# A two-layer streaming encoder: the bias of the second pointwise product is moved from TensorE into the norm and the residual stream

### Which function is being tuned?

```python
def conv_module(h, ..., w_pw2, b_pw2):
    ...
    z = jax.nn.silu(layer_norm(z, ln_g, ln_b))
    return z @ w_pw2 + b_pw2, up[:, T:]

# in the trunk, for each layer
x = x + g1[:, None, :] * y                       # y = z @ w_pw2 + b_pw2 in layer 0
h = modulate(rms_norm(x, p['norm_ffn'][i]), sh2, sc2)
x = x + g2[:, None, :] * swiglu(h, p['w_gu'][i], p['w_down'][i])
```

### Which lines change?

The 33-row products go, with the two buffers, the load and the GpSimd instructions that prepared them. G1B, gate times bias for the three sequences, is made by VectorE for layer 0 too. X stays without it through the first norm: the squares take it as the bias of the activation (the last tile in three instructions, one for each sequence), the norm takes it as the scalar of a (X + G1B) * rstd, and the samples take it in one more VectorE addition each. GpSimd adds it to X itself, four chunks after each of the FFN blocks 2 to 5 of layer 0; the first residual addition of the FFN waits for that.

```diff
@@ make_plan
     add(("scale", 1, 0, 4, "nffn"))
-    add(("prep2",))
+    add(("g1b", 0))
     add(("lnstat",))
...
             add(("hk", t, k, wide))
...
-        add(("hbias", t, wide))
...
                 release(("gu", li, it[1]), ("guu", li, it[1], 2))
+                if li == 0 and it[1] < 6:
+                    for c in range(4 * it[1] - 8, 4 * it[1] - 4):
+                        add(("xbias", 0, c))
@@ TensorE
                     for n in range(wide):
                         w = block(("pw2", n // 2))
-                        mm(PS[HEADB[n]][:, 0:TN[t]], w[:, k, 128 * (n % 2):128 * (n % 2) + 128], hv(k, 0, t), k == 0, False)
-                elif kind == "hbias":
-                    t, wide = a
-                    pe.wait_ge(*at("brow"))
-                    for n in range(wide):
-                        i = mm(PS[HEADB[n]][:, 0:TN[t]], BROW[0:33, 128 * n:128 * n + 128], ONER[0:33, 0:TN[t]], False, True)
-                    i.then_inc(*on(("hb", t)))
+                        i = mm(PS[HEADB[n]][:, 0:TN[t]], w[:, k, 128 * (n % 2):128 * (n % 2) + 128], hv(k, 0, t), k == 0, k == KC - 1)
+                    if k == KC - 1:
+                        i.then_inc(*on(("hb", t)))
...
                     if wname == "pw2":
                         for k in range(KC):
-                            mm(PS[bi][:, 0:TN[t]], w[:, k, m:m + 128], hv(k, 0, t), k == 0, False)
-                        i = mm(PS[bi][:, 0:TN[t]], BROW[0:33, 128 * n:128 * n + 128], ONER[0:33, 0:TN[t]], False, True)
+                            i = mm(PS[bi][:, 0:TN[t]], w[:, k, m:m + 128], hv(k, 0, t), k == 0, k == KC - 1)
@@ ScalarE
-                    act(cv3(SQ[g % NSQ][:, 0:CN[lay][t]], lay, t), xv(c, lay, t), AF.Square).then_inc(*on(("sq", g)))
+                    if nm == 1:
+                        i = act(SQ[g % NSQ][:, 0:384], xv(c, 0, t, True), AF.Square, bias=G1B[:, c, 0:1])
+                        if t == 2:
+                            for s in range(2):
+                                i = act(SQ[g % NSQ][:, 384 + 16 * s:400 + 16 * s], X[:, c, 1152 + 16 * s:1168 + 16 * s], AF.Square,
+                                        bias=G1B[:, c, 1 + s:2 + s])
+                    else:
+                        i = act(cv3(SQ[g % NSQ][:, 0:CN[lay][t]], lay, t), xv(c, lay, t), AF.Square)
+                    i.then_inc(*on(("sq", g)))
@@ VectorE
-                    tt(cv3(T1[:, c % 3, 0:n], lay, t), xv(c, lay, t, True), cv3(RSTD[:, t % 2, 0:n], lay, t),
-                       ALU.mult).then_inc(*on(("t1", nm, t, c)))
+                    if nm == 1:
+                        i = stt(T1[:, c % 3, 0:n], xv(c, 0, t, True), G1B[:, c, 0:1], RSTD[:, t % 2, 0:n], ALU.add, ALU.mult)
+                    else:
+                        i = tt(cv3(T1[:, c % 3, 0:n], lay, t), xv(c, lay, t, True), cv3(RSTD[:, t % 2, 0:n], lay, t), ALU.mult)
+                    i.then_inc(*on(("t1", nm, t, c)))
...
-                        i = tt(w, X[:, :, 1152 + 16 * s:1168 + 16 * s],
+                        xs = X[:, :, 1152 + 16 * s:1168 + 16 * s]
+                        if nm == 1:
+                            settle(tt(w, xs, G1B[:, :, 1 + s:2 + s].to_broadcast([128, KC, 16]), ALU.add))
+                            xs = w
+                        i = tt(w, xs,
                                RSTD[:, 0, 384 + 16 * s:400 + 16 * s].unsqueeze(1).to_broadcast([128, KC, 16]), ALU.mult)
...
-                    if li == 0 and G == 0 and n == 0:
+                    if li == 0 and G == 0:
                         d.wait_ge(*at("mod", 0, 5))
+                        d.wait_ge(*at("xb", 0, n))
@@ GpSimd
                 elif kind == "xbias":
-                    c, = a
+                    li, c = a
+                    if li == 0:
+                        g.wait_ge(*at("sq", 47))
+                        g.wait_ge(*at("smp", 1, 2, 1))
+                        g.wait_ge(*at("t1", 1, 2, KC - 1))
+                        g.wait_ge(*at("g1b", 0))
                     nc.gpsimd.tensor_scalar(out=X[:, c, 0:1152], in0=X[:, c, 0:1152], scalar1=G1B[:, c, 0:1], scalar2=None, op0=ALU.add)
                     for s in range(2):
                         xx = X[:, c, 1152 + 16 * s:1168 + 16 * s]
                         i = nc.gpsimd.tensor_scalar(out=xx, in0=xx, scalar1=G1B[:, c, 1 + s:2 + s], scalar2=None, op0=ALU.add)
```

More of the change, by code:

```diff
@@ L254, in norm_sq @@
     def norm_sq(nm, c, t, key):
-        add(("sq", nsq[0], NORM_LAY[nm], c, t, key))
+        add(("sq", nsq[0], nm, c, t, key))
         pend.append((nm, t, nsq[0]))
@@ L338, in make_plan @@
             bi = HEADB[n - wide]
-            add(("grp", "pw2", n, t, bi, True))
+            add(("grp", "pw2", n, t, bi))
             norm_flush(len(pend) - 1)
@@ L349, in make_plan, with proj_rest @@
         pump(g_, 40)
-    def proj_rest(wname, li, lay, nm, bl, xkey, bias):
+    def proj_rest(wname, li, lay, nm, bl, xkey):
         items = [(b, h, t) for b in bl[:-2] for h in range(2) for t in range(3)]
@@ L358, in proj_rest @@
             key = ("grp", wname, n, t)
-            add(("grp", wname, n, t, x % 4, bias))
+            add(("grp", wname, n, t, x % 4))
             if not any(it[0] == b for it in items[x + 1:]):
@@ L380, in proj_rest @@
         return last_tile(nm, key)
-    gen_in = proj_rest("pw2", 0, 0, 1, [4, 5, 6, 7], lambda n, t: ("xr", t, n // 4), True)
+    gen_in = proj_rest("pw2", 0, 0, 1, [4, 5, 6, 7], lambda n, t: ("xr", t, n // 4))
     def ffn(li, nm, gen_in):
@@ L483, in make_plan @@
     add(("alend", held[2]))
+    add(("g1b", 1))
     for s in range(nstep + 6):
@@ L517, in make_plan @@
         if s % 4 == 1 and s // 4 < KC:
-            add(("xbias", s // 4))
+            add(("xbias", 1, s // 4))
     for s in (2, 3):
@@ L522, in make_plan @@
     add(("scale", 3, 1, 4, "nffn"))
-    gen_in = proj_rest("wo", 1, 1, 3, list(range(8)), lambda n, t: ("xb", n), False)
+    gen_in = proj_rest("wo", 1, 1, 3, list(range(8)), lambda n, t: ("xb", 1, n))
     gen_in = ffn(1, 4, gen_in)
@@ L550, in build_program @@
     vecsT = dt_in("vecsT", (128, NVEC))
-    bpw2_d = dt_in("bpw2", (1, D))
     wcv = dt_in("wcv", (128, KC, 4 * NSLOT))
@@ L637, in build_program @@
         WS = carve(UBraw, 24000, (128, 2, KC, 16), F32)
-        BST = carve(UBraw, 0, (128, D), F32)
-        BROW = carve(UBraw, 8192, (128, D), BF16)
-        ONER = carve(UBraw, 12288, (128, 416), BF16)
         KT = SLOT3[:, 0:2 * NKT].rearrange("p (a b) -> p a b", b=NKT)
@@ L859, in pe_program @@
                 elif kind == "grp":
-                    wname, n, t, bi, bias = a
+                    wname, n, t, bi = a
                     pe.wait_ge(*at("w", wname, n // 2))
@@ L1059, in act_program @@
                     if k == 1:
+                        q.wait_ge(*at("g1b", 0))
                         q.wait_ge(*at("scale", 1))
@@ L1088, in act_program @@
                 elif kind == "sq":
-                    g, lay, c, t, key = a
+                    g, nm, c, t, key = a
+                    lay = NORM_LAY[nm]
                     q.wait_ge(*at(*key))
@@ L1441, in dve_program @@
                     d.wait_ge(*at(*a[0]))
-                    d.wait_ge(*at("mod", 1, 2))
-                    tt(G1B[:], MOD[:, 1, 32:48, :], VTs[:, VO["bo"]:VO["bo"] + 16].unsqueeze(2).to_broadcast([128, KC, 3]),
-                       ALU.mult).then_inc(*on(("g1b",)))
+                elif kind == "g1b":
+                    li, = a
+                    o = VO[("bpw2", "bo")[li]]
+                    d.wait_ge(*at("mod", li, 2))
+                    tt(G1B[:], MOD[:, li, 32:48, :], VTs[:, o:o + 16].unsqueeze(2).to_broadcast([128, KC, 3]),
+                       ALU.mult).then_inc(*on(("g1b", li)))
+                    d.wait_ge(*at("g1b", li))
                 elif kind == "s_bias":
@@ L1510, in pool_program @@
                     nc.gpsimd.dma_start(out=STB, in_=stU).then_inc(*on(("ld_stb",), None, 16))
[L1511 to L1519, removed]
                 elif kind == "nap":
@@ L1536, in pool_program @@
                         nc.gpsimd.dma_start(out=VS[:, s, 0, :, 0:64], in_=cv[s].rearrange("p (g c) -> p g c", c=64)).then_inc(*on(("cache",), None, 16))
-                elif kind == "alend":
-                    g.wait_ge(*at("g1b"))
+                elif kind == "g1b" and a[0] == 1:
+                    g.wait_ge(*at("g1b", 1))
                     g.wait_ge(*at(*hb_key(2, 2, KC - 1)))
@@ L1555, in pool_program @@
                         i = nc.gpsimd.tensor_scalar(out=xx, in0=xx, scalar1=G1B[:, c, 1 + s:2 + s], scalar2=None, op0=ALU.add)
-                    i.then_inc(*on(("xb", c)))
+                    i.then_inc(*on(("xb", li, c)))
         def sp_program():
@@ L1582, in sp_program @@
                     nc.sync.dma_start(out=ucT[128 * c:128 * c + 128, :], in_=UFs[:, c % 2, :]).then_inc(*on(("uf", c), f"uf{c % 2}", 16))
-                elif kind == "prep2":
-                    q.wait_ge(*at("cv", 15, 3))
```

(3 more changed lines are left out.)

### Where does the old version spend its time?

The page is one execution under the profiler, slowest core; times in us unless marked ns, Lnnn a source line. Parts: engine busy times, 40 slices in busy tenths (PEclk is TensorE's granted clock), DMA queues, the critical chain, the costliest instruction groups (busy, mean ns, idle before and its releaser), DMA issues.

```text
span 3232.2 us, 55884 instructions; the slowest of 8 cores (3214.7 to 3232.2 us)
## 1 busy us (share of the span) xinstructions
PE 3002.0 (93%) x21834; PEld 1805.9 (56%) x21834; DVE 1178.7 (36%) x2585; ACT 673.8 (21%) x1413; POOL 266.0 (8%) x438
## 2 busy tenths in 40 slices
PE   1299997999999999999999999999999999999997
PEld 0055554455555555555555556566666666666664
DVE  0443334533144122141321758935132323131417
ACT  1132223422000000000001568824100000000012
POOL 0000001001000000000000113401000000000000
PEclk9599998999999999999999999889999999999999
DMA  9956775544776677777774222233443544454443
GB/s 194 195 108 129 139 139 120 139 87 90 125 124 112 114 129 131 128 125 125 123 128 79 43 59 61 56 66 66 70 75 53 92 79 69 76 77 69 77 78 109
DMA packets 78913, 327.77 MB, mean 101 GB/s; under 512 B 20849, under 2 KB 39921, under 8 KB 44465
## 3 DMA queue, kind: packets, MB, share of 16 engines
q0 software_dynamic: 41200, 283.66, 50.3%
q1 hardware_dynamic: 37458, 40.54, 4.3%
HBM read 593.07 MB, written 10.19 MB: 187 GB/s over the span
## 4 chain that ended last, share of the span: by engine, by line
PE 85%; DVE 6%; issue 3%; ACT 2%; DMA 2%; SPq 2%; another core or an unknown queue 1%; DVEq 0%; POOL 0%; ACTq 0%; POOLq 0%
PE ps L751 85%; SPq L1567 1%; DVE X L1200 1%; DMA X<-xT 1%; ACT SCR L1004 1%; DVE SCR L1197 1%; DVE SCR L1369 1%; DVE X L1197 1%; ACT HB L1004 1%; DMA UBraw<-UBraw 1%; DVE UBraw L1462 0%; DVE SCR L1250 0%; ACT UBraw L1004 0%; DVE RING L1197 0%
## 5 line engine op out<-in xcount | busy, mean ns | idle before, releaser
L751 PE MATMUL ps<-HB,RING 128*128 128x384 bf16 (+2 forms) x11712 | 1926.1, 324 | 45.4 <-ACT HB L1004 24.6
L751 PEld LDWEIGHTS ps<-HB,RING 128*128 128x128 bf16 x11712 | 1137.2, 98 | 783.1 <-issue 87.2
L751 PE MATMUL ps<-UBraw,RING 128*128 128x384 bf16 (+3 forms) x5248 | 814.8, 313 | 1.8 <-ACT UBraw L1004 0.8
L751 PEld LDWEIGHTS ps<-UBraw,RING 128*128 128x128 bf16 x5248 | 493.3, 98 | 302.7 <-issue 19.7
L1200 DVE SCALAR_TENSOR_TENSOR X<-ps,MOD,X 128x16 f32<-128x16 f32 (+2 forms) x1120 | 453.3, 445 | 437.8 <-PE ps L751 435.4
L1197 DVE TENSOR_TENSOR UBraw<-ps,SCR 128x384 bf16<-128x384 f32 (+2 forms) x264 | 144.3, 547 | 1164.1 <-PE ps L751 1159.3
L1004 ACT ACTIVATE SCR<-ps 128x384 f32<-128x384 f32 (+4 forms) x314 | 155.3, 495 | 1756.2 <-PE ps L751 1756.0
L1004 ACT ACTIVATE SCR<-X 128x384 bf16<-128x384 f32 (+3 forms) x224 | 135.4, 608 | 251.5 <-DVE X L1200 245.8
L751 PE MATMUL ps<-SCR,ONESB 128*32 128x296 bf16 (+3 forms) x368 | 85.8, 339 | 78.6 <-ACT SCR L1004 74.9
L1508 POOL DMA_DIRECT2D RING<-wgu x88 | 46.8, 531 | 1135.4 <-PE ps L751 1119.9
L751 PE MATMUL ps<-RING,SCT 128*32 128x512 bf16 x768 | 61.9, 413 | 55.7 <-DMA RING<-wmod 33.1
(11 more groups left out here) (107 smaller groups left out, 1124.6 us busy)
## 6 DMA issues: line engine op xcount, KB each, us to landing
RING<-wmod POOLq DMA_DIRECT2D x96, 1024.0 KB, 13.6
RING<-wgu POOLq DMA_DIRECT2D x88, 1024.0 KB, 8.5
RING<-wdn POOLq DMA_DIRECT2D x40, 1024.0 KB, 9.2
RING<-wpw POOLq DMA_DIRECT2D x24, 1024.0 KB, 14.2
RING<-wqkv POOLq DMA_DIRECT2D x10, 1024.0 KB, 8.7
X<-xT SPq DMA_DIRECT2D x4, 2368.0 KB, 54.1
RING<-wo POOLq DMA_DIRECT2D x8, 1024.0 KB, 7.9
X<-xT SPq DMA_DIRECT2D x8, 768.0 KB, 4.4
```

Source lines behind the costliest of these rows:

```text
L751: return nc.tensor.matmul(out, lhsT=lhsT, rhs=rhs, start=start, stop=stop, **kw)
```

### What were the times without the change?

| | |
|---|---|
| median of 3 runs | 3377.22 us (3233.38 to 3575.98) |
| profiled execution | 3233.23 us |
| its span, slowest core | 3232.2 us (cores 3214.7 to 3232.2) |
| mean granted TensorE clock of the cores | 0.970 to 0.973 |
| TensorE matmul busy | 3002.0 us, 93% of the span |
| VectorE / ScalarE / GpSimd busy | 1178.7 / 673.8 / 266.0 us |
| chain that ended last | TensorE 85%, VectorE 6%, ScalarE 2% |
| a weight block of 1 MB, issue to landing | 13.6 us (wmod), 8.5 us (wgu) |
| GpSimd's 16-column bias addition in layer 1 | 0.32 us, two for each chunk |
| second pointwise product, first norm | about 540 to 750 us of the span |

### What happened to the run time?

New time over old: 0.997, so close to no change.

The changed kernel takes 0.997 of the time before, 95% interval 0.9957 to 0.9984. On 3233 to 3238 us that is 9.7 us, between 5 and 14.

What follows compares the result with a forecast made beforehand. The kernel was taken as bound by TensorE, busy 93% of the span. Removing 48 products was to save 12.0 + 3.2, about 15 us, less 1 us for added instructions and 1 us for bank waits: 3220 us against 3233, range 3210 to 3233.

Steps and rivals of the forecast that it cites:

- no clear gain or loss at 2%: Whole kernel: within 2% of the time before 0.98, faster by over 2% 0.01, slower 0.01.
- The step that carries the gain, what the products cost: Second pointwise product: 20 groups at 0.36 us and 12 at 0.40 make 12.0, 16 others about 3.2; sum 15 us.
- the premise that all of it comes off the end: Second pointwise product: TensorE is the bound there too, so what is taken from it comes off the end.
- what was given back for that: Taken off the 15 us: 1 us for added squares and small adds, another 1 us for bank waits.
- the 12 groups of that width: Second pointwise product, 416 columns: 33-row product put at 0.40 us a group, with 2.78 us for sixteen products.
- hardly a gap: Second pointwise product: groups follow each other almost without gaps on TensorE, busy for 93% of the span.
- 1 us for the norm's added instructions: Last tile's short squares on ScalarE and two small adds on VectorE: 1 us given back.
- 1 us for waits for a bank: Bank waits that no longer hide once the products are gone: another 1 us given back.
- the short squares: Last tile, two per chunk, near 0.2 us each on ScalarE; off the path except behind the last group.
- the late loads: FFN: every other weight load issued about 15 us late, lands in 13.6, about 35 us before use; TensorE unaffected.
- The way to no gain that was feared: GpSimd falls behind the 17 us rhythm, loads stack up, TensorE waits 4 us in each of four blocks: 3236 us.

### Why was the prediction right on the whole, and where its sum was off?

It said 3220 us, 13 us less than before, range 3210 to 3233, with no clear gain or loss at 2%. The ratio was 0.997 (0.9957 to 0.9984), 9.7 us less, between 5 and 14, and a run took 3224.8 to 3227.4 us. The step that carries the gain, what the products cost, was right; the premise that all of it comes off the end was not, and what was given back for that was less than a quarter of what it came to (2 of 8.8 us).

**Main cause.** Taking the 48 products of 33 rows from TensorE gives the gain. With them taken out and nothing put in their place the kernel took 0.9965 of its time (0.9951 to 0.9978), and the stage from the second pointwise product to the first down product fell from 320.7 to 311.7 us on average. With the bias put in elsewhere it is 314.8 us. The whole gain is larger than those 5.9 us since the slowest core sets the time: before, it was a core whose clock fell twice in the stage (322.0 us), and the slowest core of the changed kernel's first die has 315.4, which makes 6.6. The stage also began 2.0 us earlier there (558.1 to 556.1 us), which no run ties to the change; the rest of the 9.7 us lies well inside the interval.

**What the products cost: right.** The step was that a 33-row product among 128-row ones costs about 0.20 us more than its columns, which with 48 of them made 15.2 us. One term of it was off by arithmetic: sixteen products of 416 columns were put at 2.78 us, scaled from 2.60 at 384, where the proportion gives 2.82, as measured. With it the 12 groups of that width cost 0.36 us each and not 0.40, and the sum is 14.7 us. Work on TensorE in the stage fell by 14.7 us. With the same products over 128 rows, so with no change of shape, it fell by 6.8 us against 7 reckoned, and the kernel took 0.9985 of its time (0.9973 to 0.9997). The Trainium skill, "TensorEngine Tiling (Array Packing)", section Key Properties, says that a change of tiling mode drains TensorE. The trace agrees as far as it shows about 0.10 us on either side of a product of another shape; whether 33 rows are another mode, and whether a drain is what fills these 0.10 us, it does not show.

**What stays with TensorE as waits: too small.** The prediction had the groups of products follow each other with hardly a gap; before the change the stage already held 16.1 us of waits, the three longest of 2.5 to 2.9 us. The sum gave back 1 us for the norm's added instructions and 1 us for waits for a bank. The trace shows 5.0 us. With only the products taken out, 2.6 us of it are already there: TensorE arrives earlier at the banks that VectorE reads out and at ScalarE's squares, which run at their own pace (waits for VectorE of 3.4 and 3.5 us where it was 2.6 and 2.8). The rest comes with the norm's new form. Putting back VectorE's old operation, 0.57 instead of 0.61 us, 48 times, made the stage 1.5 us shorter; one square in place of three made it about 0.4 us shorter on the cores that can be compared. Both are single executions, and 1.2 us of what the norm's new form costs were not traced to an instruction. The prediction took the short squares to be the cost (0.2 us each, measured 0.29) and overlooked that VectorE's operation and the square itself (0.52 to 0.61 us) grow 48 times in a stretch where TensorE waits for both engines.

**The clock: missing from the sum.** The prediction priced all of the stage at one clock. But behind each of the three longest waits, now 3.2 to 3.9 us, the granted clock falls to 1.2 GHz for 3.4 to 6.8 us on all eight cores, where before four cores did not fall at all. The loss is 7.4 us instead of 3.6. That it follows from TensorE's standing still was shown by filling the three waits with 56 products that nobody reads: all three falls went, on all cores, and the stage was 3.3 us shorter with 9.1 us more work in it. The length of a wait does not settle it alone: 2.6 us cost four cores their clock and not the other four, and with the products only taken out one core kept it at 3.5 us. The Trainium skill, "TensorE: Matmul & The Clock Gate", part 1, says that the slow clock is the state at rest and that activity releases it; the runs agree, 7.4 us lost with the waits open and 3.2 with them filled.

So: 15.2 - 1 - 1 = 13 forecast, 14.7 - 5.0 - 3.8 = 5.9 found in the stage's mean. That the whole came as near as 9.7 us is in part luck: the slowest core before was one that had been losing by the clock already, and the 2.0 us ahead of the stage came on top.

**GpSimd: right.** A chunk was said to take 3.84 us and four chunks 15.4, inside the 15.5 us between weight issues, with TensorE not seeing the late loads. Measured: 3.20 us for the large addition, the four from 758.37 to 773.48 us, 15.1 us, and not one wait of TensorE between 743 and 858 us. The way to no gain that was feared, GpSimd falling behind the rhythm of the weight loads and 3236 us, did not come about, though only 1 us was to spare between the delayed issue and the next.

### What carries over to other kernels?

A small matmul is priced by the steps from start to start on either side of it, not by its columns: if its shape differs from its neighbours' it costs more, and padding it to their shape, with zeros, can be a first gain. When work is taken from the busiest engine, look at the two or three longest waits near it: they grow by part of what was removed, and on TensorE the clock behind a grown wait (here from 2.6 to 3.4 us) can fall on cores that kept it before, which cost 3.8 us beside the 5.0 of the waits. Before work is moved to another engine, ask not how busy that engine is on average but whether the critical engine waits for it in that stretch; 0.05 us more on each of 48 operations of VectorE, in the chain that TensorE waited for, went with a stage 1.5 us longer, while 61 us on GpSimd held up no product. And when a gain is a few us, compare the stretch that was changed, core by core: the stretch behind it, the same in all kernels, differed by up to 3.5 us between cores here.

### What was not expected of the hardware?

- A product of 33 rows and 384 columns between products of 128 rows cost 0.36 us, and over 128 rows, with 416 columns, one cost 0.17.
- The same wait had two outcomes: at 2.6 us the clock fell on four cores and not on the other four; at 3.4 us it fell on all eight. Another, of 3.5 us, cost seven cores their clock and not the eighth.
- 9.1 us of products that nobody reads made the stage 3.3 us shorter.
- ScalarE's square of 128x384 took 0.52 us on average without and 0.61 us with a bias operand read from SBUF.
